# Attention items interleaved with half tiles of the value, gate and output projections

## The edit

The items are reordered: all sixteen "d" items, then all sixteen "m" items. After the scores of each item TensorE runs one filler: half a tile of the projections av, mv and mo (24 halves), then half a tile of the output projection of token tiles 0 and 1 (8 halves). These projections are no longer run ahead of the items; mo's weights are loaded last of the seven. The weight splits are cut in halves. One item less than before lies between the scores and their transposes, and the norms of the "d" and the "m" results are separate steps. The output projection of tiles 2 and 3 is run after the items, and residual, norm, turn and router are done tile by tile between its pieces. GpSimd's preparation for the experts is reordered: part of it now stands behind the last item's norm. The diff, cut to its core:

```diff
-UNITS_1 = ["mq", "mk", "mo", "aq", "ak", "av", "mv", "out0", "out1"]
+UNITS_1 = ["mq", "mk", "aq", "ak", "av", "mv", "mo", "out0", "out1"]
...
-ITEMS = [(i, h, kind) for i in range(TT) for h in range(HEADS) for kind in "dm"]
-FIN_STEP = 13
-BANKS = {"d": (2, 3, 6, 7), "m": (4, 5, 1, 0)}
+ITEMS = [(i, h, kind) for kind in "dm" for i in range(TT) for h in range(HEADS)]
+N_D = len(ITEMS) // 2
+S_BANKS, AT_BANK, O_BANKS, FILL_BANK = ((2, 3), (4, 5)), 6, (7, 1), 0
+FILL_1 = [(u, n) for u in ("av", "mv", "mo") for n in range(TT)]
+NORMED = [(u, n) for u in ("aq", "ak") for n in range(TT)]
...
+            def project(u, n, key, channel_major, parts=(0, 1), bank=None):
...
+                        if (i * DT + k) // (3 * DT // 2) not in parts:
+                            continue
...
                 project("mk", n, ("mk", n), True)
-            for n in range(4):
-                project("mo", n, ("mo", n), False)
...
+            def out_piece(c, t, k0, k1, bank):
+                w = unit(pe, f"out{c}").rearrange("p (k c) -> p k c", k=DT)
+                key = ("o", c, t)
+                if k0 == 0:
+                    if c == 0:
+                        left(pe, ("F", t, "d"))
+                        left(pe, ("F", t, "m"))
+                    open_turn(pe, key, bank)
+                for k in range(k0, k1):
+                    a = HT[:, k, t * P:(t + 1) * P] if k < HEADS else MIXA[:, k - HEADS, t * P:(t + 1) * P]
+                    ins = pe.matmul(ps[:, bank, :], a, w[:, k, :], start=(k == 0), stop=(k == DT - 1))
+                if k1 == DT:
+                    fill_turn(ins, key)
+                    last_turn[f"out{c}"] = key
+
+            def filler(n):
+                q, half_ = divmod(n, 2)
+                if q < len(FILL_1):
+                    project(*FILL_1[q], FILL_1[q], False, (half_,), FILL_BANK)
+                else:
+                    t, c = divmod(q - len(FILL_1), 2)
+                    out_piece(c, t, half_ * DT // 2, (half_ + 1) * DT // 2, FILL_BANK)
+
...
-            for n in range(len(ITEMS) + 3):
+                transposes(("F", i, "m"), AT_BANK, NM, HEADS)
+
+            for n in range(len(ITEMS) + 2):
                 if n < len(ITEMS):
                     scores(n)
-                if 2 <= n <= len(ITEMS) + 1:
-                    turned(n - 2)
-                if n >= 3:
-                    outputs(n - 3)
-                if n >= FIN_STEP and (n - FIN_STEP) % 8 == 0:
-                    final((n - FIN_STEP) // 8)
-            final(TT - 1)
-
...
-
-
-            for t in range(TT):
+                    filler(n)
+                if n == 1:
+                    normed_turn(len(NORMED) - 1)
+                if n >= 2:
+                    outputs(n - 2)
+                if 1 <= n <= len(ITEMS):
+                    turned(n - 1)
+                if 7 <= n < 23 and (n - 7) % 4 == 0:
+                    final_d((n - 7) // 4)
+                if 23 <= n < 35 and (n - 23) % 4 == 0:
+                    final_m((n - 23) // 4)
...
+            def turn_h(t):
                 pe.wait_ge(hn_ready, t + 1)
                 for c in range(2):
...
+            for c in range(2):
+                out_piece(c, 2, 0, DT, c)
+            final_m(TT - 1)
+            turn_h(0)
+            turn_h(1)
+            out_piece(0, 3, 0, DT, 0)
+            pe.wait_ge(router_in, 64)
+            open_turn(pe, "route", 7)
+            route(0)
+            route(1)
+            out_piece(1, 3, 0, DT, 1)
+            turn_h(2)
+            turn_h(3)
+            route(2)
+            fill_turn(route(3), "route")
...
-            last_use = {0: "mv", 1: "av", 2: "mv", 5: "mv", 3: "out0", 4: "out1"}
+            last_use = {1: "mv", 0: "mo", 2: "mo", 5: "mo", 3: "out0", 4: "out1"}
...
+            def square_x(t):
+                if t:
+                    act.wait_ge(sumsq, TT + 8 + t)
+                act.activation(JUNK3, X[:, t, :], ACT.Square, accum_out=st[:, 4 + t:5 + t]).then_inc(sumsq, 1)
...
+            for n in range(len(ITEMS) + 2):
+                if n == N_D:
+                    for t in range(TT):
+                        act.dma_start(HN[:, t, :], xt[:, t, :]).then_inc(x_in[t], 16)
                 if n < len(ITEMS):
                     exps(n)
-                if n >= 2 and ITEMS[n - 2][2] == "d":
-                    key, W = ("AT", n - 2), (ITEMS[n - 2][0] + 1) * P
+                if n == 1:
+                    normed_out(len(NORMED) - 1)
+                if n in (0, 1):
+                    hi_1(5, n)
+                if n in (8, 9):
+                    hi_1(6, n - 8)
...
-                    act.wait_ge(sumsq, TT + 8 + t - 1)
-                act.activation(JUNK3[:, t % 2, :], X[:, t, :], ACT.Square, accum_out=st[:, 4 + t:5 + t]).then_inc(sumsq, 1)
-            for t in range(TT):
-                act.wait_ge(hn_ready, t + 1)
-                act.dma_start(h_rows[t * P:(t + 1) * P, :], HN[:, t, :]).then_inc(h_out, 16)
+                square_x(t)
+                for u in ((0, 1) if t == 2 else (2, 3)):
+                    act.wait_ge(hn_ready, u + 1)
+                    act.dma_start(h_rows[u * P:(u + 1) * P, :], HN[:, u, :]).then_inc(h_out, 16)
...
+            def residual(c, t):
+                vec.wait_ge(x_in[t], 32)
+                s = slice(c * 512, (c + 1) * 512)
+                dst = HN if t < 2 else X
+                leave(vec.tensor_tensor(dst[:, t, s], HN[:, t, s], filled(vec, ("o", c, t)), ALU.add), ("o", c, t))
 
...
+            for n in range(len(ITEMS) + 2):
+                if n < N_D:
+                    maximum(n)
+                elif n < len(ITEMS):
+                    decayed(n)
+                    if n + 1 < len(ITEMS) and ITEMS[n + 1][1] == 0:
+                        wrow_next(n + 1)
+                if 6 <= n < 22 and (n - 6) % 4 == 0:
+                    final_d((n - 6) // 4)
+                if 22 <= n and (n - 22) % 4 == 0:
+                    mean_final((n - 22) // 4, "m")
+                if 1 <= n <= N_D:
+                    mixed(n - 1)
+                if n in (2, 3):
+                    lo_1(5, n - 2)
+                if n in (10, 11):
+                    lo_1(6, n - 10)
+                if n % 2 and len(FILL_1) <= n // 2 < N_D:
+                    t, c = divmod(n // 2 - len(FILL_1), 2)
+                    residual(c, t)
+                if N_D < n <= len(ITEMS):
+                    at_out(n - 1)
+                if 5 <= n < 21 and (n - 5) % 4 == 0:
+                    mean_final((n - 5) // 4, "d")
+                if 21 <= n and (n - 21) % 4 == 0:
+                    gated_m((n - 21) // 4)
+                if 22 <= n and (n - 22) % 4 == 0:
+                    final_m((n - 22) // 4)
+            mean_final(TT - 1, "m")
+            final_m(TT - 1)
+            ms2(0)
+            ms2(1)
+            vec.wait_ge(gain2_in, 16)
+            normed_rows(0)
+            normed_rows(1)
+            residual(0, 2)
+            residual(1, 2)
+            turned_rows(0)
+            turned_rows(1)
+            ms2(2)
+            normed_rows(2)
+            residual(0, 3)
+            residual(1, 3)
+            turned_rows(2)
+            ms2(3)
+            normed_rows(3)
+            turned_rows(3)
```

More of the change, by code:

```diff
@@ L84 @@
          + [("ak", t) for t in range(TT)]
-         + [(k, t) for t in range(TT) for k in ("fd", "fm")] + [("n2", t) for t in range(TT)]
+         + [(k, t) for k in ("fd", "fm") for t in range(TT)] + [("n2", t) for t in range(TT)]
          + [("l1", t) for t in range(TT)] + [("l2", t) for t in range(TT)])
-ITEMS = [(i, h, kind) for i in range(TT) for h in range(HEADS) for kind in "dm"]
-FIN_STEP = 13
-BANKS = {"d": (2, 3, 6, 7), "m": (4, 5, 1, 0)}
+ITEMS = [(i, h, kind) for kind in "dm" for i in range(TT) for h in range(HEADS)]
[3 more added lines that the diff above has]
+NORMED = [(u, n) for u in ("aq", "ak") for n in range(TT)]
 def build(nc, A, out):
@@ L249, in build @@
         w_ready = sem("w_ready")
-        fin_sq = sem("fin_sq")
+        fin_d_sq = sem("fin_d_sq")
+        fin_m_sq = sem("fin_m_sq")
         fin_in = sem("fin_in")
         fin_ready = sem("fin_ready")
+        x_kept = sem("x_kept")
         hn_ready = sem("hn_ready")
@@ L481, in _, with normed_turn @@
             fill_turn(ins, "gcols")
-            names = [(u, n) for u in ("aq", "ak", "av", "mv") for n in range(4)]
-            for k, (u, n) in enumerate(names):
+            def normed_turn(k):
+                left(pe, NORMED[k])
+                transposes(("T",) + NORMED[k], 6 + k % 2, (ND, NM)[k % 2], HEADS)
+            for k, (u, n) in enumerate(NORMED):
                 project(u, n, (u, n), False)
-                if 1 <= k <= 8:
-                    left(pe, names[k - 1])
-                    transposes(("T",) + names[k - 1], 6 + k % 2, (ND, NM)[(k - 1) % 2], HEADS)
+                if k:
+                    normed_turn(k - 1)
             def scores(n):
@@ L528, in outputs @@
```

(204 more changed lines are left out.)

149 lines of the change are left out of this document (61 added, 88 removed).

## What the kernel has to compute

```python
proj = rms_norm(x, norm1_w) @ w_in                  # 1024 -> 3592
mqk, mv, mo, mi, mf, aq, ak, av = split(proj)
mq, mk = split(silu(causal_conv(mqk)))
hm = mlstm(mq, mk, mv, gates mi, mf)                # 4 heads of 128, causal, decay by the gates
hm = rms_norm(sigmoid(mo) * hm)                     # "m"
q, k = rms_norm(aq), rms_norm(ak)                   # two halves of 64 per head
attn = softmax(q1 k1) - lam * softmax(q2 k2)        # masked by chunks of 64
ha = rms_norm(attn @ av)                            # "d"
x = x + concat(hm, ha) @ w_out                      # 1024 -> 1024
h = rms_norm(x, norm2_w)
logits = h @ w_group, h @ w_expert                  # router: 4 groups, 32 experts, top 2
```

## Baseline

| | |
|---|---|
| time before, median of 3 runs | 1669.06 us (1668.47 to 1674.99) |
| the profiled execution: its own time / its span | 1669.94 / 1668.0 us |
| busy: TensorE, VectorE, ScalarE, GpSimd | 1481.8, 926.6, 732.7, 199.8 us |
| busy with the matmuls of the output projection (L569), of the router (L585) | 59.1, 10.6 us |
| mean granted TensorE clock over the span | 0.915 |

### One profiled run, no edit

How to read it: one execution, slowest core, us unless ns; L and a number is a source line. 1 busy time by engine, 2 the same in 40 slices (tenths; PEclk the granted TensorE clock), 3 DMA queues, 4 the chain that set the end, 5 groups by cost and what they waited for, 6 DMA issues and landing times.

```text
span 1668.0 us, 19236 instructions
## 1 busy us (share of the span) xinstructions
PE 1481.8 (89%) x6529; PEld 1081.2 (65%) x6530; DVE 926.6 (56%) x1050; ACT 732.7 (44%) x847; POOL 199.8 (12%) x249
## 2 busy tenths in 40 slices
PE   7899988788499999999999968979699999969968
PEld 6788754434377677777777744544388788858746
DVE  6833145413688888888888852462634224421543
ACT  4333222201388888888888841341123213321120
POOL 1011000013211111211111110130000000000030
PEclk8999867788599999999999988979799999979979
DMA  5122410023099999999999976200012222222201
GB/s 203 66 86 101 175 78 1 0 91 128 30 394 387 389 392 398 378 394 384 411 380 395 384 217 194 88 13 14 0 51 101 101 102 101 101 101 99 77 7 44
DMA packets 65683, 294.35 MB, mean 176 GB/s; under 512 B 17950, under 2 KB 20060, under 8 KB 53340
## 3 DMA queue, kind: packets, MB, share of 16 engines
q1 hardware_dynamic: 53100, 270.61, 42.5%
q10 hardware_dynamic: 7168, 14.59, 2.4%
q0 software_dynamic: 5360, 8.40, 1.6%
HBM read 289.91 MB, written 12.85 MB: 182 GB/s over the span
## 4 chain that ended last, share of the span: by engine, by line
PE 62%; DVE 17%; issue 10%; ACT 5%; DMA 2%; DVEq 2%; POOL 1%; SPq 0%; ACTq 0%; POOLq 0%
PE ps L794 11%; PE ps L815 10%; DVE ring_r L1741 8%; PE ps L457 7%; PE ps L619 5%; PE ps L569 3%; PE ps L768 3%; PE ps L847 3%; PE ps L653 3%; ACT hi L1284 2%; PE ps L412 2%; PE ps L646 2%; PE ps L501 2%; PE ps L675 2%; PE ps L536 2%
## 5 line engine op out<-in xcount | busy, mean ns | idle before, releaser
L1741 DVE TENSOR_TENSOR ring_r<-ring,hi 128x2048 fp32r<-128x2048 f32 x192 | 426.5, 2285 | 42.4 <-ACT hi L1284 42.4
L1284 ACT ACTIVATE hi<-ring 128x2048 fp32r<-128x2048 f32 x192 | 356.4, 1908 | 2.5 <-PE ps L600 2.5
L1465 DVE TENSOR_TENSOR ring_r<-ring,ring_r 128x4096 fp32r<-128x4096 f32 x25 | 110.6, 4425 | 174.0 <-ACT ring_r L1155 174.0
L815 PE MATMUL ps<-ring_r,ats 128*128 128x512 f32 x768 | 179.0, 396 | 4.0 <-DVE ats L1871 3.2
L815 PEld LDWEIGHTS ps<-ring_r,ats 128*128 128x128 f32 x768 | 147.2, 192 | 35.8 <-issue 4.8
L1155 ACT ACTIVATE ring_r<-ring 128x4096 fp32r<-128x4096 f32 x25 | 90.5, 3620 | 167.2 <-PE ps L815 133.7
L1014 POOL TENSOR_TENSOR rsv<-msv,half 128x1 f32<-128x1 f32 (+2 forms) x32 | 33.4, 1044 | 840.2 <-DVE msv L1425 840.2
L619 PE MATMUL ps<-ring_r,XTS 128*128 128x512 f32 x512 | 129.2, 395 | 1.8 <-DVE XTS L1746 1.8
L619 PE MATMUL ps<-hi,XTS 128*128 128x512 f32 x512 | 126.6, 389 | 0.0
L653 PE MATMUL ps<-hi,HIDS 128*64 128x512 f32 x512 | 126.4, 400 | 0.0
L794 PE MATMUL ps<-ring_r,ring_r 128*128 128x512 f32 x512 | 123.1, 393 | 1.8 <-DVE hi L1859 1.8
(11 more groups left out here) (295 smaller groups left out, 1903.6 us busy)
## 6 DMA issues: line engine op xcount, KB each, us to landing
ring<-in_w_gate SPq DMA_DIRECT2D x32, 2048.0 KB, 9.7
ring<-in_w_up SPq DMA_DIRECT2D x32, 2048.0 KB, 12.0
ring<-in_w_down SPq DMA_DIRECT2D x32, 2048.0 KB, 9.8
ring<-in_w_ff SPq DMA_DIRECT2D x16, 2048.0 KB, 8.3
ring<-in_w_in SPq DMA_DIRECT2D x8, 2048.0 KB, 8.4
X<-in_x ACTq DMA_DIRECT2D x8, 512.0 KB, 5.3
ring<-in_w_out SPq DMA_DIRECT2D x2, 2048.0 KB, 7.6
M<-results ACTq DMA_DIRECT2D x8, 512.0 KB, 7.3
```

The costliest lines, as they stand in the source:

```text
L815: ins = pe.matmul(ps[:, 2 * t + c, :], ATS[a][:, 4 * (n % 4) + k, t * P:(t + 1) * P], w[b][:, k, c * 512:(c + 1) * 512], start=(n % 4 == 0 ...
L1284: act.activation(HI[u][:, c], ring[:, s, c], ACT.Copy).then_inc(w_hi, 1)
L1465: vec.tensor_tensor(ring_r[s][:, :], ring[:, s, :], split_hi[j % 2][:, :].bitcast(F32), ALU.subtract).then_inc(s_lo, 1)
L1741: vec.tensor_tensor(ring_r[s][:, c], ring[:, s, c], HI[u][:, c].bitcast(F32), ALU.subtract).then_inc(w_lo, 1)
```

## Expected

TensorE was taken to bound the changed stretch, with waits and a low clock in the items. Ideal 65 us, less 12 for gaps and 4 for aq, plus 5 in the tail, gives 54 us: 1615 us, range 1598 to 1642.

## Measured

Run time went down by 3.1%.

| | before | after |
|---|---|---|
| median | 1668.76 us (4 runs, 1667.36 to 1674.99) | 1618.73 us (4 runs, 1617.46 to 1620.24) |
| profiled execution: span | 1668.0 us | 1615.5 us |
| mean granted TensorE clock over the span | 0.915 | 0.94 |

The ratio is 0.9694, 95% interval 0.9667 to 0.972: 50 us less, faster as forecast, and 3.7 us above the predicted time.

The account below looks back on a forecast made before the run.

Parts of the forecast that it names:

- the item stage pays twice: Attention items, 147.5 us: TensorE loses time in gaps waiting for VectorE and ScalarE, and through clocks of 0.51 to 0.79.
- 82 us of full-speed work: Item stage: busy time times clock, 66.6 us in 120 us, about 82 us in all; ideal gain 65 us.
- 12 us of waits: Item stage: 12 us taken off for gaps left by pipeline fill and drain, split passes and norm steps.
- took off 4 us: Projections: aq right behind mk has no mo tiles to hide its split weights, costing 4 us.
- The tail by tiles: Last output matmul to router's end, 24.4 us: some 12 us left, 7 us of work moved ahead, 5 us gained.
- The expert stage and the second block stay: After the router: the expert stage and the second block were forecast to stay as before.
- The strongest way to the other side: Merged stage: short waits each iteration, clock 0.70, 250 us against 241, total 1678 us; chance of slower by over 0.5%: 0.06.
- the sum of 54 us: Whole kernel: total forecast gain, 65 - 12 - 4 + 5 = 54 us, giving 1615 us.

## Looking back

### Why the prediction was right, and which step of it failed

The main cause of the 50 us is that TensorE now has other work among the attention items. With the same order of items but the projections put ahead of them and behind them, the kernel took 1691.0 us, against 1618.7 us with them interleaved and some 1670 us before.

- The bound. The forecast said that the item stage pays twice, for TensorE's waits and for the low clock that goes with them. Both were shown. The waits went from 32.6 to 10.0 us, the granted clock from 0.71 to 0.99, and the items' own busy time from 114.9 to 87.4 us. Where these waits lay the forecast did not say: 28.0 of the 32.6 us were four long ones, while VectorE normed a finished token tile. With the new order, but nothing interleaved, these were gone, and 31.8 us of short ones, at most 1.9 us each, had come; the work put among the items took them down to 10.0 us. That the clock is a cause by itself was shown by adding one idle matmul to each item of the kernel with nothing interleaved: 26.6 us more work, counted at full clock, and a stage of 151.5 instead of 171.2 us, with the score matmuls down from 790 to 571 ns. The Trainium skill, on the page "TensorE: Matmul & The Clock Gate", section "Loop structure matters more than you think", says that the loop nest decides whether matmuls stay warm; the traces agree, with a granted clock of 0.59 for the items with nothing between them and 0.99 with the projections between them.
- The size of the stage. The forecast put the items at 82 us of full-speed work and 12 us of waits, 94 us; measured were 87.4 and 10.0 us, 97.4 us. Busy time times clock was 5 us short as an estimate of the work.
- The forecast took off 4 us because the projection aq now stands right behind mk, with no mo tiles in between to hide the split of its weights. They did not come: TensorE was busy for 49.4 of 49.4 us from 80 us to the first scores, which came 65.4 us earlier than before, just the time of the twelve projection tiles that moved.
- The tail by tiles (residual, norm, turn and router between the last pieces of the output projection) was put at 5 us. With the tail put back in its old order the router ended 6.0 us later, 0.4 of them from ahead of the items; so 5.6 us. Against the kernel before it is 4.1 us, from 52.7 to 48.6 us for the same work.
- "The expert stage and the second block stay" is the step that failed. From the router's end to the first expert matmul it took 30.9 us, before 27.8 us. Two selects of GpSimd (1.95 us each) now run while VectorE does the first steps of the routing: two operations that take 0.17 us without them took 1.72 and 1.84 us. With the selects moved, those two were back at 0.17 and 0.18 us. The selects stood behind GpSimd's part in the last norm before, too, but were over at 418.8 us, ahead of the router's end at 423.35. Two things made them meet the routing: some 4 us more of preparation now stand ahead of them, and the router ends 10.8 us after that last norm step, before 18.1 us. With the tail in its old order, and GpSimd's work as changed, the selects were over 2.4 us ahead of the router's end, and the stretch took 27.8 us again.
- The strongest way to the other side, a clock of 0.70 over the items and projections together and a time of 1678 us, did not come, but was no idle fear: the new order with nothing interleaved ran at 0.59.

The sum, by the two traces: 50.1 us in the item stage, 4.1 us from there to the router's end (52.7 to 48.6 us for the same work), less 0.2 us by which the fillers' 93.9 us exceed the 93.7 us that these projections took apart, less 3.1 us in the routing, which makes 50.9 us at the first expert matmul. The last 1.6 us of the spans' 52.5 us lie behind it (1216.9 to 1215.3 us); in three variants with the same code there it was 1216.5 to 1217.8 us, so no cause is given to them.

That the sum of 54 us came so near is luck in part, as its errors have both signs. The item stage gained 2.9 us less than forecast, the stretch to the router's end 0.9 us less, and the routing lost 3.1 us; against them stand the 4 us that were taken off for aq and did not come.

### What to carry to other kernels

When TensorE goes through a stage in short pieces between waits, price the stage at both clocks: here 27.5 of the 50.1 us were the same matmuls run faster. Independent work already in the program is the filler that costs nothing extra, here in pieces of 2.8 and 3.4 us; three useless matmuls for each item kept the clock as high (0.99), but that kernel took 1699.7 us. Reordering the items without putting the work in cost 20 us here. When a wait is put down to an engine, look at what that engine waits for itself: the longest waits here ended with a copy on ScalarE that was held up by VectorE's norms. And when work moves, look at what will now run beside GpSimd's preparation: a VectorE operation with two inputs that took 0.17 us became one of 1.7 us.

### What the runs showed of the hardware

- One useless matmul per item, on top of the kernel with nothing interleaved, made the item stage 19.7 us shorter (171.2 to 151.5 us) while the granted clock went from 0.59 to 0.89. A gain of 5 us or more was expected.
- Equal waits in total did not give equal clocks. The kernel before waited 32.6 us, mostly in four waits of 6.2 to 7.5 us, at 0.71; the new order without fillers waited 31.8 us, in waits of at most 1.9 us spread over the items, at 0.59. From 220 to 320 us of the latter the granted clock was 0.50, its lower level, in every window of 25 us, with TensorE busy for 18.3 to 21.7 us of each. What makes the difference was not tried.
- Two GpSimd selects of 1.95 us each held up a VectorE operation with two inputs until the select had ended, while a reduction with one input ran beside the first of them in 0.17 us. The Trainium skill, "GPSIMD Engine Reference", section "1. Specifications", says that GpSimd's access to the on-chip memory is shared with VectorE and contends with VectorE operations that read two inputs from that memory; the two timelines agree, with 1.72 us beside a select and 0.17 us without.
